# Two transformer blocks on one core: another order of the attention groups, and another opening

## What was changed

The order of the attention groups is another; the semaphore counts for kind A follow from a list of the steps that are of kind A. The constants' load moves from GpSimd's queue to the front of SyncE's, ahead of x. Five filling products stand ahead of the first sum of squares. Filling products between the gates' products stay at k = 1 and 2 only.

```diff
-ATT_GROUPS = [("A", 0), ("A", 1), ("B", 0), ("C", 0), ("C", 1), ("B", 1), ("C", 2), ("C", 3), ("B", 2), ("B", 3)]
+ATT_GROUPS = [("A", 0), ("B", 0), ("A", 1), ("B", 1), ("C", 0), ("C", 1), ("C", 2), ("C", 3), ("B", 2), ("B", 3)]
...
+A_STEPS = [n for n in range(ATT_STEPS) if step(n)[0] == "A"]
...
+            nc.sync.dma_start(consts[:, :, :], A["consts"]).then_inc(sem("in_consts"), 16)
             nc.sync.dma_start(h[:, :, :], A["x"]).then_inc(sem("in_x"), 16)
...
-            nc.gpsimd.dma_start(consts[:, :, :], A["consts"]).then_inc(sem("in_consts"), 16)
...
-                    pool.wait_ge(sem("minima"), UNITS_2 * layer + 2 * (n - 3) + 2)
+                    pool.wait_ge(sem("minima"), UNITS_2 * layer + 2 * A_STEPS[n - 3] + 2)
...
             for t in range(DT):
+                if t == 0:
+                    pe_busy(4, 5)
                 pe.wait_ge(sem("first_sq"), t + 1)
...
-                if 0 < k < DT - 1:
+                if 0 < k < 3:
                     pe_busy(4, 1)
...
-                            dve.wait_ge(sem("biases"), 2 * ST * layer + n + 1)
-                            last = nc.vector.tensor_tensor_reduce(prob(unit), src, bias_a(n)[:, u, :],
+                            a = A_STEPS.index(n)
+                            dve.wait_ge(sem("biases"), 2 * ST * layer + a + 1)
+                            last = nc.vector.tensor_tensor_reduce(prob(unit), src, bias_a(a)[:, u, :],
```

## The program it belongs to

```python
def reference(x, c, ...):
    x = first_block(x, c, ...)
    return second_block(x, ...)

def first_block(...):
    mod = silu(c) @ w_ada + b_ada            # shift, scale, gate, twice
    xn = rmsnorm(h, norm1_g) * (1 + sc1) + sh1
    p = xn @ w_in                            # includes 4 input and 4 forget gates
    ...

def second_block(...):
    for l in range(2):
        x = x + 0.5 * swiglu(rmsnorm_2(x, ...), ...)
        x = x + token_mixing(rmsnorm_2(x, mix_norm[l]), ...)
        x = x + 0.5 * swiglu(rmsnorm_2(x, ...), ...)
    return rmsnorm_2(x, final_norm)

def token_mixing(...):
    out_a = dilated_attention(...)   # 4 heads, window bias: kind A
    out_b = mla_attention(...)       # 8 heads: kind B
    out_c = diff_attention(...)      # 4 heads, two softmaxes each, then rmsnorm: kind C
    return concat(out_a, out_b, out_c) @ w_out
```

## Baseline

| | before |
| --- | --- |
| median of 3 runs | 3317.37 us (3317.34 to 3318.82) |
| profiled execution | 3315.46 us |
| its span | 3313.7 us |
| TensorE busy | 3229.7 us (97%) |
| VectorE busy | 1857.2 us (56%) |
| ScalarE busy | 502.6 us (15%) |
| GpSimd busy | 234.5 us (7%) |
| chain that ended last | TensorE 89%, VectorE 5%, issue 2% |

### Its profile

How to read it: one execution, slowest core, us unless ns; L and a number is a source line. 1 busy time by engine, 2 the same in 40 slices (tenths; PEclk the granted TensorE clock), 3 DMA queues, 4 the chain that set the end, 5 groups by cost and what they waited for, 6 DMA issues and landing times.

```text
span 3313.7 us, 35279 instructions
## 1 busy us (share of the span) xinstructions
PE 3229.7 (97%) x13970; PEld 2519.1 (76%) x13970; DVE 1857.2 (56%) x3138; ACT 502.6 (15%) x1043; POOL 234.5 (7%) x202
## 2 busy tenths in 40 slices
PE   7999999999999999999999999999999989999998
PEld 2788844888888888874448888888888744488887
DVE  5356835664348764563746664466645537466643
ACT  3111121100011000104621000100001046200000
POOL 2344400000000000003000000000000030000000
PEclk9999999999999999999999999999999999999999
DMA  5244311222222222223012222222222130122221
GB/s 231 77 153 165 140 51 39 76 89 89 89 80 89 89 86 83 86 72 121 1 43 85 89 89 80 97 79 89 86 85 97 59 121 1 51 80 86 89 86 54
DMA packets 42997, 286.13 MB, mean 86 GB/s; under 512 B 5232, under 2 KB 5232, under 8 KB 11984
## 3 DMA queue, kind: packets, MB, share of 16 engines
q1 hardware_dynamic: 38736, 270.81, 23.1%
q0 software_dynamic: 4096, 13.06, 1.2%
HBM read 279.66 MB, written 2.10 MB: 85 GB/s over the span
## 4 chain that ended last, share of the span: by engine, by line
PE 89%; DVE 5%; issue 2%; DVEq 1%; ACT 1%; POOL 1%; DMA 1%; POOLq 0%; ACTq 0%
PE ps L771 71%; PE ps L494 6%; PE ps L513 5%; PE ps L1091 2%; PE ps L1059 1%; PE ps L869 1%; PE ps L1073 1%; DVE arena L2012 1%; DVE arena L2029 0%; DVEq L2025 0%; PE ps L1030 0%; PE ps L1023 0%; DVE arena L1783 0%; PE ps L853 0%; DMA xn<-in_log_c 0%
## 5 line engine op out<-in xcount | busy, mean ns | idle before, releaser
L771 PE MATMUL ps<-arena 128*128 128x256 f32 x5200 | 1192.1, 379 | 3.3 <-POOL arena L673 2.6
L771 PEld LDWEIGHTS ps<-arena 128*128 128x128 f32 x5200 | 988.7, 190 | 139.5 <-POOL arena L673 3.4
L771 PE MATMUL ps<-arena,ring 128*128 128x256 f32 x2576 | 601.0, 379 | 0.0
L771 PEld LDWEIGHTS ps<-arena,ring 128*128 128x128 f32 x2576 | 489.4, 190 | 66.5
L771 PE MATMUL ps<-xn,ring 128*128 128x256 f32 x2272 | 521.1, 380 | 9.6 <-ACT xn L1242 3.7
L771 PEld LDWEIGHTS ps<-xn,ring 128*128 128x128 f32 x2272 | 432.1, 191 | 78.4 <-issue 8.0
L1452 DVE TENSOR_TENSOR arena<-arena,ps 128x512 f32<-128x512 f32 x162 | 111.3, 687 | 521.9 <-PE ps L771 490.2
L1428 DVE TENSOR_TENSOR arena<-ring 128x512 f32<-128x512 f32 x182 | 122.8, 675 | 351.5 <-PE ps L771 351.1
L771 PE MATMUL ps<-xn,arena 128*128 128x256 f32 x1264 | 302.0, 379 | 0.0
L771 PEld LDWEIGHTS ps<-xn,arena 128*128 128x128 f32 x1264 | 240.2, 190 | 32.7
L494 PE MATMUL ps<-arena,ring 128*128 128x512 f32 x456 | 197.2, 593 | 1.6 <-issue 1.6
(11 more groups left out here) (292 smaller groups left out, 2329.9 us busy)
## 6 DMA issues: line engine op xcount, KB each, us to landing
ring<-in_w_up_a SPq DMA_DIRECT2D x44, 1024.0 KB, 4.8
ring<-in_w_up_b SPq DMA_DIRECT2D x44, 1024.0 KB, 4.8
ring<-in_w_ff SPq DMA_DIRECT2D x32, 1024.0 KB, 4.8
ring<-in_w_ada SPq DMA_DIRECT2D x24, 1024.0 KB, 4.9
ring<-in_w_down_a SPq DMA_DIRECT2D x16, 1024.0 KB, 4.8
ring<-in_w_down_b SPq DMA_DIRECT2D x16, 1024.0 KB, 4.8
ring<-in_w_in SPq DMA_DIRECT2D x14, 1024.0 KB, 4.8
ring<-in_w_out SPq DMA_DIRECT2D x12, 1024.0 KB, 4.9
```

The source lines that it names most:

```text
L771: mm = nc.tensor.matmul(out_ap, w, operand(product, quads[i]), start=at not in opened, stop=last_chunk and i == len(quads) - 1, skip_group ...
```

## A guess before measuring

TensorE, busy for 97% of the span, was taken as the bound, so only its idle stretches could shorten; opening about +0.6 us and two attention layers +2.4 to +4 gave about +3.6 us: 3321 us, range 3313 to 3327.

## Measured

The kernel now needs 0.57% more time.

| | before | after |
| --- | --- | --- |
| median | 3317.36 us (4 runs, 3315.76 to 3318.82) | 3339.33 us (4 runs, 3335.8 to 3339.65) |
| ratio, 95% interval | | 1.0057 (1.0046 to 1.0069) |
| span of the profiled execution | 3313.7 us | 3334.1 us |
| mean granted clock | 0.993 | 0.986 |

What follows compares the result with a forecast made beforehand.

Steps and rivals of the forecast that it cites:

- The C run: Attention, each layer: with all C together, the weighing product's 3.37 us idling and the 3.35 us reciprocal both show, +3.4.
- A and B interleaved: Attention, each layer: B between the two A groups removes GpSimd waits of 0.96 and 1.25 us, about -2.2.
- The opening: Kernel start: last gate product gains 1.4 us, lower clock takes about 2 us from products behind; sum about +0.6 us.
- net +1.2 per layer, up to +2: Attention: +3.4 and -2.2 us netted, +2 if the first B group starts at lower clock; two layers +2.4 to +4.

## Review

### Why the prediction was wrong

**The outcome.** The kernel took 3339.33 us where 3321 had been forecast and 3327 was the upper bound. The main cause is that the four attention groups of kind C now stand in one run (the C run): with only these put together the kernel took 3334.5 us instead of 3319.2, and with the A and B groups interleaved but C left in two pairs it took 3316.2 us.

**The C run, forecast at +3.4 us a layer.** The mechanism was right and the size too small: the four C groups took 57.67 us instead of 53.01 in the first layer and 5.0 us more in the second. In C VectorE is the limit; in the second C pair before it was busy for 25.99 of 27.15 us. Before, the weighing product in that pair (TensorE's product of earlier probabilities with their values) ran under VectorE's 3.35 us reciprocal of the head norm, the norm behind a pair of C groups; now the product falls ahead of the reciprocal, VectorE idles for it, and each shows. With the first head norm moved out of the C run the four groups went from 57.77 to 53.94 us, about the 4.03 us of VectorE's work that was moved, while VectorE still idled 5.24 us for the product. What the forecast left out is the clock of the product: it had been counted at its full-speed idle time of 3.37 us. In the C run TensorE was busy for 10.39 of 12 us at full clock; over the next 22 us, in which it first waited 1.50 us for VectorE, the granted clock was 0.70, the product took 5.29 us instead of 3.65, and VectorE idled for 5.01 us.

**The step from C to B, not in the forecast at all.** This is the missing term: +3.4 us in each layer. One step behind the reciprocal of a C pair's head norm ScalarE takes its square root, with a table load of 1.28 us on either side. Before, the root of the first pair stood in the middle of C groups, where VectorE was the limit (busy for 12.23 of 13 us there) and ScalarE had time. With four C groups in a run this root falls on the first exponentials of the B group behind the run, for which TensorE waits (3.56 us). With that one root replaced by a copy, so without its table loads, the B group took 15.21 us in both layers, instead of 17.93 and 17.88: 2.7 of the 3.4 us. The whole kernel took 3331.0 us (13.4 over its runs of before) instead of 3336.6 (17.5 over); the intervals of these two overlap, so the size rests on the group and not on the whole times. Part of it is again the clock: the scores behind the wait took 3.39 us at a granted clock of 0.58. In the kernel where only the C groups were put together, the same scores took 1.98 us at full clock in the first layer, behind a wait of 2.09 us, and 3.78 us at 0.50 in the second, behind a wait of 3.60 us; the group took 16.45 and 19.53 us there. So the wait comes every time, and what it costs in all went from 1.9 to 5.0 us. The forecast followed the head norm on VectorE and not on ScalarE. The Trainium skill, "ScalarE: Activation LUTs", section "Table sets: the hidden batching unit", has the rule that would have led there: exp and sqrt lie in different sets, and functions should be called in batches by set; in this trace each root between exponentials does bring two loads of 1.28 us.

**A and B interleaved, forecast at -2.2 us a layer.** The reason held in half. Of the two waits for GpSimd that were to go by putting a B group between the A groups, 0.96 and 1.25 us in layer 1, the first went; at the last step of the second A group VectorE still waits for GpSimd, 1.09 us with the interleaving alone and 1.12 us with the whole change. With the interleaving alone, attention became 2.5 us shorter in each layer of the profiled execution (191.65 and 192.86 us instead of 194.15 and 195.38), so the size came near for a reason that only in part was the one given, and the whole time did not move beyond its interval (0.9993, 0.9984 to 1.0003). With the whole change the first four groups were 1.3 us longer in layer 1 and 0.8 us shorter in layer 2. In layer 1 TensorE's first scores and turns of the B group ran at the lower clock (the scores of one step 3.62 us; 1.88 us in the kernel with the interleaving alone), which the forecast had allowed for with less than a microsecond. Up to there both kernels take the same steps; over the ten layers of the five kernels that begin with A, B, A this first B group took 15.03 to 17.79 us, so much of its length is that of the execution and not of the order.

**The opening, forecast at +0.6 us.** The direction came as described, the size did not. The inverse root of the sum of squares was ready 3.6 us earlier (ScalarE finished it at 23.99 us instead of 27.58), and the last tile came as late as ever (44.55 us, 44.47 before). TensorE, left alone between the gates' products, met the last of them and the products behind at 1.2 GHz (granted clock 0.50): the last gate product took 1.92 us and ended 0.3 us earlier, where 1.4 had been counted, and the products behind took 1.8 us more, near the 2 that had been counted. The large products began 1.45 us later instead of 0.6. With the opening alone the kernel's ratio to before was 1.0009 (1.0000 to 1.0017).

**The sum, and the step that failed.** Forecast for attention: +2.4 to +4 us in two layers. Measured in the traces: +16.9. The failing step was "net +1.2 per layer, up to +2". It put the step from C to B at nothing, where the traces show about 3.4 us a layer; it was about 1.5 us a layer short in the C run, and 3.5 and 1.4 us short in the A and B groups (+1.3 and -0.8 where -2.2 had been counted). Some 4 us more came ahead of attention, and cannot be told from what the stretch from 340 to 440 us does by itself.

Not tried: the head norm later and the root left out at once, and the C run with TensorE kept busy. So it is argued and not shown that the lower clock of the weighing product makes up what the C groups lost beyond the forecast.

### What to carry to other kernels

A stage that changes kind from group to group hides the work of one kind under another; when equal groups are put together, every piece of work that hung a fixed number of steps behind a group (here the weighing product, the reciprocal and the root) has to be looked up at its new place, on each engine that takes part. In this kernel the two table loads around a square root showed no cost among the C groups, where VectorE was busy for 12.23 of 13 us, and 2.7 us where TensorE waited for the next exponentials. A product's duration should be taken at the clock that TensorE is granted where the product will stand, and not at that of its old place.

### What was not expected of the hardware

The first 440 us varied by 8 us between profiled executions whose instructions there are the same: the first output weights were asked for at 440.5, 443.0, 445.2, 445.3, 447.3 and 448.3 us. Between 340 and 370 us GpSimd waits for the ring's loads there and TensorE for GpSimd; in the trace of before TensorE waited 2.36 and 0.27 us for GpSimd's sums at two places, and after the change, with this stretch's instructions unchanged, 2.62 and 2.38 us. What starts it was not tracked down.

TensorE's busy share says little of its clock in C. In all five kernels with the four C groups in a run the granted clock was 0.68 to 0.72 over the 22 or 23 us that begin 12 us into the run, though TensorE's rows show it busy for 20.07 of 22 us after the change: at the lower clock the same products fill the time in which VectorE sets the pace. In each of the five, the scores slow down within two steps of a wait of 1.50 us for VectorE's row extremes in layer 1. Before, the same waits stand at the end of each C pair (1.15 us at 1596.10, 2.16 us at 1636.82 us in layer 1) and slow scores follow there too, 3.24 and 2.07 us, but there a B group follows and not another C pair. That the wait is what brings the clock down was not tested; a run of C with filling products in that wait would tell.
